# Row gathers and top-k searches that carry their waits, in a two-layer hybrid diffusion block with a PEER expert FFN

**Profiler page.** How to read it: one execution, slowest core, us unless ns; L and a number is a source line. 1 busy time by engine, 2 the same in 40 slices (tenths; PEclk the granted TensorE clock), 3 DMA queues, 4 the chain that set the end, 5 groups by cost and what they waited for, 6 DMA issues and landing times.

```text
span 5875.8 us, 64032 instructions
## 1 busy us (share of the span) xinstructions
PE 4020.7 (68%) x23448; PEld 2399.3 (41%) x23448; DVE 3199.4 (54%) x7529; ACT 700.2 (12%) x1475; POOL 2779.7 (47%) x2602
## 2 busy tenths in 40 slices
PE   7889776777998964554456677888897544334446
PEld 5677543335565842221124434456685400000001
DVE  5421688567624885756644404645378775664430
ACT  2310122114000001000000001233200100000000
POOL 0000143566432445777776761000024677777775
PEclk9999888879999986665567888899999755555556
DMA  7545575899987989999999994121469999999999
GB/s 274 199 169 164 180 247 182 284 326 324 318 289 264 357 325 340 385 372 397 362 405 406 405 400 167 39 56 49 136 231 368 339 390 392 403 363 402 409 405 374
DMA packets 628584, 1747.51 MB, mean 297 GB/s; under 512 B 84344, under 2 KB 182520, under 8 KB 626608
## 3 DMA queue, kind: packets, MB, share of 16 engines
q0 software_dynamic: 379904, 1384.47, 62.0%
q1 hardware_dynamic: 216880, 302.74, 15.5%
q10 hardware_dynamic: 31488, 56.23, 2.7%
HBM read 1711.16 MB, written 32.07 MB: 297 GB/s over the span
## 4 chain that ended last, share of the span: by engine, by line
DMA 17%; PE 13%; issue 12%; POOL 9%; DVE 8%; ACT 1%; POOLq 0%; ACTq 0%; DVEq 0%
DMA arena<-in_peer_v,arena 11%; POOL arena L3367 9%; DMA arena<-in_peer_u,arena 5%; PE bank L850 3%; PE bank L1381 2%; DVE arena L2438 2%; PE bank L1424 2%; PE bank L1303 1%; PE bank L861 1%; PE bank L1325 1%; DVE arena L1725 1%; PE bank L1353 1%; PE bank L1255 1%; PE bank L946 1%; DVE arena L2302 0%
## 5 line engine op out<-in xcount | busy, mean ns | idle before, releaser
L3367 POOL DMA_INDIRECT arena<-in_peer_u,arena x1280 | 1431.0, 1118 | 1981.8 <-DVE arena L2328 843.6
L2438 DVE CUSTOM_DVE_ANT_0 arena<-arena 128x1024 f32<-128x1024 f32 x1280 | 1541.1, 1222 | 990.6 <-DMA arena<-in_peer_u,arena 974.6
L1424 PE MATMUL bank<-arena 128*32 128x256 f32 x10240 | 1113.0, 532 | 1234.9 <-DMA arena<-in_peer_v,arena 1229.5
L3367 POOL DMA_INDIRECT arena<-in_peer_v,arena x1280 | 1324.2, 1035 | 702.0 <-PE bank L1424 340.3
L1424 PEld LDWEIGHTS bank<-arena 128*32 128x32 f32 x10240 | 252.1, 127 | 2042.2 <-DMA arena<-in_peer_v,arena 1900.4
L850 PE MATMUL bank<-arena 128*128 128x512 f32 (+1 forms) x1600 | 637.4, 551 | 38.0 <-DVE arena L1949 10.4
L1303 PE MATMUL bank<-arena 128*128 128x256 f32 x2560 | 624.9, 405 | 21.3 <-DVE arena L2277 12.3
L1303 PEld LDWEIGHTS bank<-arena 128*128 128x128 f32 x2560 | 513.9, 204 | 134.5 <-issue 49.9
L850 PEld LDWEIGHTS bank<-arena 128*128 128x128 f32 x1600 | 317.4, 205 | 305.8 <-issue 287.7
L1381 PE MATMUL bank<-arena 128*128 128x256 f32 x1280 | 295.9, 393 | 33.4 <-DVE arena L2199 21.2
L1325 PE MATMUL bank<-arena 128*128 128x256 f32 x1280 | 289.3, 383 | 11.3 <-ACT arena L3078 4.5
(11 more groups left out here) (278 smaller groups left out, 3772.1 us busy)
## 6 DMA issues: line engine op xcount, KB each, us to landing
arena<-in_w_in SPq DMA_DIRECT2D x152, 1024.0 KB, 9.5
arena<-in_mod_w POOLq DMA_DIRECT2D x20, 2048.0 KB, 12.0
arena<-in_peer_wq SPq DMA_DIRECT2D x40, 1024.0 KB, 6.4
arena<-in_w_branch SPq DMA_DIRECT2D x30, 1024.0 KB, 5.4
arena<-in_w_out SPq DMA_DIRECT2D x20, 1024.0 KB, 7.1
arena<-in_peer_u,arena POOLq DMA_INDIRECT x1280
arena<-in_peer_v,arena POOLq DMA_INDIRECT x1280
arena<-in_w_branch SPq DMA_DIRECT2D x20, 512.0 KB, 8.0
```

Source lines behind the costliest of these rows:

```text
L1424: i = mm(banks[6 + g // 2][32 * j:32 * j + 32, (g % 2) * W:(g % 2 + 1) * W], G["ws"][:, g, 32 * m:32 * m + 32], G["row"][ROW_BUFFER["v", i ...
L2438: v.tensor_tensor_reduce(u, u, G["h2"][it % 2], 1.0, 0.0, ALU.mult, ALU.add, G["dots"][:, n:n + 1]).then_inc(*pr.step("dot", it, n))
L3367: fl.done(eng.indirect_dma_start(G["row"][x], None, table, bass.IndirectOffsetOnAxis(ids[:, n:n + 1], 0)), f"row_landed{x}", (kind + "_lan ...
```

**Starting point.**

| what | value |
| --- | --- |
| time, median of 3 runs (lowest to highest) | 5876.12 us (5868.26 to 5893.91) |
| span of the profiled execution, which is its own time | 5875.8 us, 64032 instructions |
| PE (TensorE) busy | 4020.7 us, 68% |
| DVE (VectorE) busy | 3199.4 us, 54% |
| POOL (GpSimd) busy | 2779.7 us, 47% |
| ACT (ScalarE) busy | 700.2 us, 12% |
| DMA | 1747.51 MB, mean 297 GB/s over the span |
| gathers of u | 1280, mean 1118 ns on POOL; 1981.8 us of idle before them |
| gathers of v | 1280, mean 1035 ns on POOL; 702.0 us of idle before them |
| chain that ended last, by engine | DMA 17%, PE 13%, issue 12%, POOL 9%, DVE 8%, ACT 1% |

**Reference program.**

```python
def block(xb):                              # 128 tokens of width 1024
    q = (xb @ wq).reshape(-1, 8, 2, 128)                 # 8 heads, two halves
    s = einsum('nhcd,ckd->nhck', q, keys)                # 128 keys per half
    sv, si = lax.top_k(s, 16)
    cand = sv[:, :, 0, :, None] + sv[:, :, 1, None, :]   # 16 x 16 candidates
    cv, ci = lax.top_k(cand.reshape(..., 256), 16)
    expert = i1 * 128 + i2                               # keys that ci names
    gate = softmax(cv)
    u_sel, v_sel = take(u, expert), take(v, expert)      # 128 rows per token
    act = gelu(einsum('nd,nhkd->nhk', xb, u_sel))
    return einsum('nhk,nhkd->nd', gate * act, v_sel)
```

**Patch.** Ahead of each gather that waits for its buffer's reader, ahead of the gathers that wait for indices or for the end of a stage, and ahead of eight steps of each head's search, the kernel before lets a semaphore instruction (`sem_inc` on a semaphore that nothing else uses) take the wait. The change leaves these instructions out, so that the wait is carried by the gather or by the search itself. In `centre`, which follows the last one, the wait goes to the instruction there.

```diff
 def top_keys(r, G, S, h):
                     v.max(SV[:, c, 0:8], S[:, c, :]).then_inc(*r.step())
                 eng.wait_ge(*r.latest())
-                eng.sem_inc(fl.sem("searches_allowed"), 1)
+                pass
                 for c in (2 * h, 2 * h + 1):
                     v.match_replace(G["s2"][c % 2], SV[:, c, 0:8], S[:, c, :], -3e38).then_inc(*r.step())
...
                 eng.wait_ge(*r.latest(2))
-                eng.sem_inc(fl.sem("searches_allowed"), 1)
+                pass
...
                 eng.wait_ge(*r.latest())
-                eng.sem_inc(fl.sem("searches_allowed"), 1)
+                pass
...
 def candidates(r, G, h):
                 eng.wait_ge(*r.latest())
-                eng.sem_inc(fl.sem("searches_allowed"), 1)
+                pass
                 v.max(CV[:, h, 0:8], CAND).then_inc(*r.step())
...          (the same ahead of match_replace, the second max, max_index, and at the end)
 def gather(kind, it, n):
                     if step:
                         eng.wait_ge(*at(*step))
-                        eng.sem_inc(fl.sem("gathers_allowed"), 1)
+                        pass
                     table, ids = (utab, G["idxu"][it % 2]) if kind == "u" else (vtab, G["idxt"][it % IDX_RING])
                     fl.done(eng.indirect_dma_start(G["row"][x], None, table, ...
...          (the same behind the waits for idxu, for idxt and for the end of a stage)
```

**Forecast.** The prediction took the DMA queues to bound the kernel where gathers run. It gave GpSimd's gathers nothing and took 20 us off for VectorE's searches, out of 53 us freed there: 5,855 us, range 5,815 to 5,900.

**After the run.** Faster: a run takes 0.65% less time than it did.

The kernel after takes 5842.8 us (median of six runs, 5836.21 to 5847.78) against 5875.41 us before: a ratio of 0.9935, 95% interval 0.992 to 0.995, or about 33 us off. The profiled execution spans 5836.4 us, 39.4 us less than that of before; some 6 us of that are scatter, since the medians differ by 33.

The account below looks back on a forecast made before the run.

Parts of the forecast that it names:

- The way from VectorE to the end of the kernel: Of 53 us freed on VectorE, a third to a half was put on the path; 20 us were taken off.
- What a semaphore instruction costs on VectorE: In each head's search, dropping it frees about 0.11 us at six places, over 80 heads 53 us of VectorE's time.
- That GpSimd gains nothing: Gathers without their semaphore instructions gain nothing: those that need not wait begin 0.30 us after the one before either way.
- a transfer queue that is already full: Where a gather really waits for its buffer, a little delay may go, but the DMA queue it feeds is full.
- The way to slower: Gathers carrying waits start 0.1 us later; some 1,900 in full stages add 0.05 to 0.1 us each: about 6,010 us.
- the searches of a call's first block are on the path: These searches come ahead of their call's gathers; with those in early stages, they make a third to half of 53 us.
- the rest speeds dots that wait for rows in any case: VectorE time freed outside first-block and early-stage searches only speeds dots waiting for gathered rows, so it shortens nothing.
- the DMA queues set the pace: Where gathers run, moving one takes 1.32 us at 396 GB/s, while GpSimd can issue one every 1.24 us.

**Why the prediction was right, and where its reasons were wrong.**

The prediction was 5,855 us with a range of 5,815 to 5,900, 20 us off; 5842.8 us was measured, 33 us off. The direction, the range and the engine that gives the gain were right, though the outcome that it held likeliest (within 0.5%, chance 0.48) did not come: 0.65% faster did. The way from VectorE to the end of the kernel was wrong for the larger part, so that the sum came as near as it did is partly luck.

**The main cause.** The gain comes from the searches on VectorE. With their semaphore instructions alone left out the kernel took 5851.09 us, 0.9942 of the kernel before (0.9929 to 0.9955), against 0.9935 (0.992 to 0.995) for the whole change; with those of the gathers alone left out it took 0.9998 (0.9988 to 1.0008). Shorter searches gave time in two ways: some 11 us where the first block's search of a call comes ahead of its gathers, and, by difference, some 20 us beside gathers, mostly because GpSimd's gathers were then held up less by VectorE's dots (16.1 us in two of the ten blocks).

**What a semaphore instruction costs on VectorE** was right. The prediction took 0.11 us from each of six dependent steps of a head, 53 us in all. In the trace after, such a step begins 0.035 us behind the one before instead of 0.146 us, and the five searches that can be read line by line gave back 45.5 us.

**That GpSimd gains nothing** was right, but the reason given, a transfer queue that is already full, was not. A gather whose wait is already met begins 0.30 us after the one before with and without the instruction. One that really waited for a dot (VectorE's product of a gathered u tile with the tokens, which frees the buffer) begins 0.27 us behind that dot instead of 0.81 us, but is then held by the dot that follows, and ends 1.95 us behind the first in both kernels (medians). The way to slower, a gather that carries its wait and starts 0.1 us later, did not happen.

**That the searches of a call's first block are on the path** was right: with these alone shortened the kernel took 0.9979 of the time before (0.9969 to 0.999), 11 us off (6 to 18), where the prediction's 0.67 us a head gives 16 us for the 24 heads.

**The step that failed**, though the time came out within the range, is "the rest speeds dots that wait for rows in any case", together with "the DMA queues set the pace". The prediction divided a gather's 524 KB by 396 GB/s, got 1.32 us against 1.24 us of issue, called the transfer the slower, and so gave no time for the searches that run beside gathers once the early stages are over. But that rate was itself the outcome of the issue. While the u rows of blocks 7 and 8 are gathered (ten blocks, counted from 0), the waits for buffers come to some 4 us, and the rest of the 709.3 us before is 512 issues of 1.245 us and 67.8 us by which gathers took longer than 0.94 us; the profile shows 388 GB/s at a DMA share of 1.00. While those of block 9 are gathered, beside which no search runs, the same queues carry 407 GB/s. So there was room, and what stretched the gathers there cost time.

**What stretched them is a dot on VectorE.** A gather that starts 0.37 us into a dot takes 1.67 us, one that starts 0.86 us into it 1.18 us, and one beside a search 0.94 us. The Trainium skill says under "Who interferes with whom" of its page "SBUF — State Buffer" that a VectorE instruction with two SBUF inputs contends with a GpSimd instruction that reads SBUF, and that one with at most one input outside the two-port modes does not. The trace agrees: the dot reads two tiles and holds the gather, which takes its row numbers from SBUF, for up to about a microsecond; MAX8, MATCH_REPLACE8 and FIND_INDEX8 read one, and gathers that start beside them are stretched by 0.0 us. It is not the length that does it: beside a TENSOR_TENSOR of two SBUF tiles that runs 2.29 us gathers took 1.48 us longer, beside a TENSOR_REDUCE of one that runs as long 0.0 us. That the ports to SBUF are the reason is the page's; the runs show the hold.

A head's search runs in step with the gathers, so when it becomes 0.48 us shorter at its second stage, the dot behind it begins so much earlier, and the next gather falls into its last third: 0.85 us into it instead of 0.37 us. Blocks 7 and 8 then take 16.1 us less, while block 9 takes 0.3 us less. In these two blocks the gathers in the dots right behind a search are stretched by 6.4 us instead of 15.3 us, 8.9 of the 17.0 us that gathers give back; most of the rest is in dots further on, and is seen but not traced to the search.

It is the place that counts there, not the amount. With half a microsecond of searching added again to each head in four blocks, 17 us in all, blocks 7 and 8 went back from 693.2 to 711.3 us and the kernel to 5859.97 us. With a whole microsecond added, 32 us in all, the gather fell 1.11 us into the dot, blocks 7 and 8 took 695.8 us and the kernel 5836.4 us, 0.9921 of the time before (0.9902 to 0.994): no slower than the change itself, which does that much less work.

What stays open: how the other 23 us between the two profiled executions divide. The first blocks' searches, tried alone, gave some 11 us; the rest lies in stretches of a few microseconds each, too small to tell from the scatter of one execution.

**What to carry to other kernels.**

Count a semaphore instruction in a chain of short dependent steps as a step of its own (0.11 us here), and as nothing where the engine has a gap anyway. Where a transfer's rate is near its highest, look for a stretch of the same kernel in which it is higher before calling it the limit, and add up the issuing engine's time instruction by instruction. Where two engines hold each other up and run in step, a change of half a microsecond on one can give or take more by where it puts the next collision than by the work that it saves, so test it with a delay added as well as with one taken away.

**What the hardware showed that was not expected.**

- A gather's issue on GpSimd is held by a dot of two SBUF tiles on VectorE almost to the dot's end: 0.72 us more when it starts 0.2 to 0.4 us into the dot, 0.25 us more at 0.8 to 1.0 us (means of 13 and 10 gathers in the dots right behind a search in blocks 7 and 8, before), 0.0 us beside searches. A TENSOR_REDUCE of one SBUF tile, 2.29 us long, held none of 8 gathers.
- Where a wait is carried, the record of a waiting gather begins 0.54 us sooner (0.27 for 0.81 us behind the dot), but its median end does not move (1.95 us behind the dot in both).
- VectorE's semaphore instruction costs 0.11 us between two dependent steps; GpSimd's costs nothing between two gathers whose waits are met.
